# Weighted values per head in its own half of the output partitions, and the attention carry split in two fp32r terms

**Trace summary.** One profiled execution on the slowest core, in us unless ns is written; L12 is line 12 of the kernel. 1 busy time (PEld: TensorE's weight loads), 2 busy tenths in 40 slices (PEclk: granted clock), 3 DMA queues, 4 the chain that ended last, 5 costly groups with the idle time before them and its releaser, 6 DMA issues.

```text
span 282.8 us, 3857 instructions; the slowest of 8 cores (280.0 to 282.8 us)
## 1 busy us (share of the span) xinstructions
PE 273.5 (97%) x1424; PEld 228.6 (81%) x1424; DVE 178.8 (63%) x243; ACT 175.8 (62%) x250; POOL 30.8 (11%) x48
## 2 busy tenths in 40 slices
PE   8899999999999999999999999999999999999991
PEld 3688888689999999998878875678888888888880
DVE  3468316176821332246766956799899987978973
ACT  3475777565121452337465775668998696887852
POOL 5000000010013223322111230000000000000000
PEclk9999999999999979999999999999999999999997
DMA  6999989379602200024400189999999999999501
GB/s 164 278 314 315 322 279 317 123 218 279 248 0 74 76 0 2 0 74 159 141 0 2 46 249 345 330 355 342 316 359 341 344 341 341 316 331 340 213 0 74
DMA packets 17074, 59.18 MB, mean 209 GB/s; under 512 B 2320, under 2 KB 2448, under 8 KB 17056
## 3 DMA queue, kind: packets, MB, share of 16 engines
q1 hardware_dynamic: 17056, 58.94, 63.2%
HBM read 58.41 MB, written 0.52 MB: 208 GB/s over the span
## 4 chain that ended last, share of the span: by engine, by line
PE 91%; DMA 3%; DVE 2%; ACT 2%; issue 0%; ACTq 0%; DVEq 0%
PE psum L1096 19%; PE psum L1258 16%; PE psum L1235 16%; PE psum L997 14%; PE psum L1125 5%; PE psum L1163 4%; PE psum L1091 3%; PE psum L1139 3%; PE psum L1150 3%; PE psum L1181 2%; DMA x_raw<-xt 2%; PE psum L1045 2%; PE psum L1029 1%; DMA head<-head 1%; PE psum L1246 1%; PE psum L1092 1%
## 5 line engine op out<-in xcount | busy, mean ns | idle before, releaser
L721 DVE TENSOR_TENSOR rc_lo<-raw,rc_hi 128x1024 fp32r<-128x1024 f32 x49 | 57.0, 1219 | 7.7 <-ACT rc_hi L531 7.7
L721 DVE TENSOR_TENSOR rb_lo<-raw,rb_hi 128x1024 fp32r<-128x1024 f32 x39 | 46.6, 1220 | 19.7 <-ACT rb_hi L531 19.3
L1096 PE MATMUL psum<-xt_hl,rb_hi 128*128 128x352 f32 (+2 forms) x224 | 52.4, 320 | 0.3 <-DVE kf L798 0.3
L531 ACT ACTIVATE rc_hi<-raw 128x1024 fp32r<-128x1024 f32 x49 | 48.3, 1048 | 0.2 <-DMA raw<-w_all 0.2
L531 ACT ACTIVATE rb_hi<-raw 128x1024 fp32r<-128x1024 f32 x39 | 39.9, 1051 | 11.7 <-PE psum L1096 9.5
L1096 PEld LDWEIGHTS psum<-xt_hl,rb_hi 128*128 128x128 f32 x224 | 38.4, 191 | 0.5 <-issue 0.4
L997 PE MATMUL psum<-wv_hi,xt_hl 128*128 128x512 f32 x112 | 35.1, 393 | 0.9 <-DVE xt_hl L738 0.9
L1096 PE MATMUL psum<-xt_hl,rb_lo 128*128 128x352 f32 (+2 forms) x112 | 35.5, 317 | 0.0
L997 PEld LDWEIGHTS psum<-wv_hi,xt_hl 128*128 128x128 f32 x112 | 21.1, 188 | 6.0 <-issue 1.3
L997 PE MATMUL psum<-wv_lo,xt_hl 128*128 128x512 f32 x56 | 21.9, 392 | 0.0
L1096 PEld LDWEIGHTS psum<-xt_hl,rb_lo 128*128 128x128 f32 x112 | 21.3, 190 | 0.0
(11 more groups left out here) (190 smaller groups left out, 524.2 us busy)
## 6 DMA issues: line engine op xcount, KB each, us to landing
raw<-w_all SPq DMA_DIRECT2D x91, 512.0 KB, 11.6
row<-x_rows SPq DMA_DIRECT2D x9, 512.0 KB, 6.4
x_raw<-xt SPq DMA_DIRECT2D x7, 520.0 KB, 11.1
x_tok<-x_rows SPq DMA_DIRECT2D x1, 512.0 KB, 4.9
g_final_b<-g_final SPq DMA_DIRECT2D x1, 512.0 KB, 11.1
out<-o_buf SPq DMA_DIRECT2D x2, 256.0 KB, 2.2
head<-head SPq DMA_DIRECT2D x1, 396.0 KB, 3.7
x_raw<-xt SPq DMA_DIRECT2D x1, 256.0 KB, 5.0
```

Of the source, the lines that this page charges most:

```text
L531: nc.scalar.activation(parts(n)[0], raw[raw_slot(n)][:], ACT.Copy).then_inc(hi_done, 1)
L721: nc.vector.tensor_tensor(lo, raw[raw_slot(n)][:], hi.bitcast(F32), ALU.subtract).then_inc(lo_done, 1)
L1096: ins = nc.tensor.matmul(dst, w, x, start=(k == 0 and i == 0), stop=(k == KT - 1 and i == len(passes) - 1))
```

**Timings so far.**

| | us |
|---|---|
| median of 3 runs (lowest, highest) | 286.62 (283.55, 286.96) |
| the profiled execution | 284.52 |
| its span, slowest core (all cores 280.0 to 282.8) | 282.8 |
| TensorE busy in the span | 273.5 (97%) |
| VectorE busy | 178.8 (63%) |
| ScalarE busy | 175.8 (62%) |
| GpSimd busy | 30.8 (11%) |
| TensorE's share of the chain that ended last | 91% |

**Computes.**

```python
z = jnp.einsum("bhqd,bhkd->bhqk", qb, kb) * scale
mask = jnp.arange(end)[None, :] < jnp.arange(start, end)[:, None]
log_keep = jnp.where(mask, jax.nn.log_sigmoid(-z), 0.0)
between = lax.cumsum(log_keep, axis=3, reverse=True) - log_keep
a = jnp.where(mask, jnp.exp(jax.nn.log_sigmoid(z) + between), 0.0)
outs.append(jnp.einsum("bhqk,bhkd->bhqd", a, v[:, :, :end]))
```

**Patch.** Three things change. In `weigh`, each matmul becomes two, one per head: 64 value columns, that head's query columns, and its own 64 output partitions. In the first group the carry is split by VectorE into `l_hi` and `l_lo` (fp32r), which two fp32r matmuls add in place of one fp32 matmul; in the second group the carry stays as it was. The two groups now share one buffer of running sums, which GpSimd sets to zero between them. The new semaphores' declaration is left out.

```diff
@@ -138,7 +138,9 @@
     sp_lo = at("sp_lo", [P, 2, BANK], F32R, o + 12288)
     q_tok = at("q_tok", [P, ATTN], F32, o + 16384)
     a_buf = at("a_buf", [P, 2, BANK], F32, o + 16384)
-    later = at("later", [P, 2, 2, 2, PW], F32, o + 20480)
+    later = at("later", [P, 2, 2, PW], F32, o + 20480)
+    l_hi = at("l_hi", [P, 2, PW], F32R, o + 24576)
+    l_lo = at("l_lo", [P, 2, PW], F32R, o + 26624)
 
     ht_hi = at("ht_hi", [P, KT, P], F32R, o)
     ht_lo = at("ht_lo", [P, KT, P], F32R, o + 4096)
@@ -496,15 +499,19 @@
                     o = 2 * OWN * b
                     src = sp[:, t % Z_RING, offset(t, b):offset(t, b) + 2 * width(b)].rearrange("p (a n) -> p a n", a=2)
                     if i == 0:
-                        pool.wait_ge(later_zero, 1)
+                        if t == NT:
+                            pool.wait_ge(s_ready, NT)
+                            nc.gpsimd.memset(later[:], 0.0).then_inc(later_zero, 1)
+                        pool.wait_ge(later_zero, g + 1)
                         pool.wait_ge(sp_made, t + 1)
                         if n:
                             pool.wait_ge(later_added, g * (NT - 1) + n)
                             pool.wait_ge(s_ready, t)
+                            pool.wait_ge(l_lo_made, min(t, NT) - 1)
                     else:
                         pool.wait_ge(pool_step, steps[0])
-                    old = later[:, g, n % 2 if i == 0 else (n + 1) % 2, :, o:PW]
-                    ins = nc.gpsimd.tensor_tensor(later[:, g, (n + 1) % 2, :, o:PW], old, src, ALU.add)
+                    old = later[:, n % 2 if i == 0 else (n + 1) % 2, :, o:PW]
+                    ins = nc.gpsimd.tensor_tensor(later[:, (n + 1) % 2, :, o:PW], old, src, ALU.add)
                     if i < len(TILES[t % NT]) - 1:
                         link(ins)
                     else:
@@ -894,6 +901,14 @@
                 nc.vector.tensor_copy(s_parts[0], v).then_inc(sp_hi_made, 1)
                 dve.wait_ge(sp_hi_made, t + 1)
                 nc.vector.tensor_tensor(s_parts[1], v, s_parts[0].bitcast(F32), ALU.subtract).then_inc(sp_split, 1)
+                if t:
+                    o = 2 * OWN * (TILES[t][0] + 1)
+                    sums = later[:, t % 2, :, o:PW]
+                    dve.wait_ge(later_added, t)
+                    dve.wait_ge(s_ready, t)
+                    nc.vector.tensor_copy(l_hi[:, :, o:PW], sums).then_inc(l_hi_made, 1)
+                    dve.wait_ge(l_hi_made, t)
+                    nc.vector.tensor_tensor(l_lo[:, :, o:PW], sums, l_hi[:, :, o:PW].bitcast(F32), ALU.subtract).then_inc(l_lo_made, 1)
 
             def features_lo(g):
                 for j in range(2):
@@ -1145,11 +1160,16 @@
                                 ins = nc.tensor.matmul(both(z, t, b)[:, :, width(b) - width(b2):], one,
                                                        both(s, t, b2), start=False, stop=True, skip_group_check=True)
                 if t % NT:
-                    pe.wait_ge(later_added, t // NT * (NT - 1) + t % NT)
                     n = PW - 2 * OWN * (blocks[0] + 1)
-                    ins = nc.tensor.matmul(both(z, t, blocks[0])[:, :, width(blocks[0]) - n:], neg_one[:, 0:m].bitcast(F32),
-                                           later[:, t // NT, t % NT % 2, :, PW - n:], start=False, stop=True,
-                                           skip_group_check=True)
+                    if t < NT:
+                        pe.wait_ge(l_lo_made, t)
+                        ones_of, sums_of = neg_one[:, 0:m], (l_hi, l_lo)
+                    else:
+                        pe.wait_ge(later_added, t - 1)
+                        ones_of, sums_of = neg_one[:, 0:m].bitcast(F32), (later[:, t % NT % 2],)
+                    for s in sums_of:
+                        ins = nc.tensor.matmul(both(z, t, blocks[0])[:, :, width(blocks[0]) - n:], ones_of, s[:, :, PW - n:],
+                                               start=False, stop=True, skip_group_check=True)
                 ins.then_inc(s_ready, 1)
 
             def weigh(t):
@@ -1160,10 +1180,12 @@
                 for b in TILES[t % NT]:
                     for a in range(2):
                         p = 2 * g + a
-                        ins = nc.tensor.matmul(psum[:, Y_BANK, (a + 1) * PW - width(b):(a + 1) * PW],
-                                               v_all[0:rows(b), b + 1, p * P:(p + 1) * P], piece(a_buf[:, t % 2, :], t, b, a),
-                                               start=(t % NT == 0 and b == TILES[0][0] and a == 0), stop=(b < 0),
-                                               skip_group_check=True)
+                        y = psum[:, Y_BANK, (a + 1) * PW - width(b):(a + 1) * PW].rearrange("p (c j t) -> p j c t", j=2, t=OWN)
+                        weight = piece(a_buf[:, t % 2, :], t, b, a).rearrange("p (c j t) -> p j c t", j=2, t=OWN)
+                        for j in range(2):
+                            ins = nc.tensor.matmul(y[HD * j:HD * (j + 1), j], v_all[0:rows(b), b + 1, p * P + HD * j:p * P + HD * (j + 1)],
+                                                   weight[:, j], start=(t % NT == 0 and b == TILES[0][0] and a == 0), stop=(b < 0),
+                                                   skip_group_check=True)
                 ins.then_inc(a_used, 1)
 
             def mix_out(k, n):
```

More of the change, by code:

```diff
@@ L365, in trunk @@
         later_zero, later_added, sp_hi_made = sem("later_zero"), sem("later_added"), sem("sp_hi_made")
+        l_hi_made, l_lo_made = sem("l_hi_made"), sem("l_lo_made")
         s_ready, a_made, a_used = sem("s_ready"), sem("a_made"), sem("a_used")
```

**Estimate beforehand.** The prediction took TensorE's queue to bound the kernel from about 115 to 178 us. Its terms, 286.6 - 0.7 - 3.3 - 1.8 + 0.3, gave 281.1 us, range 276.8 to 285.6 us.

**Effect.** Run time went down by 0.97%.

The changed kernel takes 282.7 us (median of 20 runs); the kernel before took 285.61 us in the same comparison. The ratio is 0.9903, 95% interval 0.9878 to 0.9927: about 1% faster. Some executions are slow, with cores at a lower granted clock (one of the changed kernel's 20 took 304.06 us); the ratios and intervals leave these out, the medians don't. The profiled execution took 282.94 us, with a span of 281.2 us on its slowest core.

A forecast was written before the change was run, and what follows sets the result against it.

The forecast's parts named there:

- stage: Where the change acts, about 115 to 178 us: TensorE busy almost without a gap, so time taken from its queue leaves the kernel.
- the two sources of the gain: TensorE's queue: weighing 0.7 us off plus 3.3 us for overlap, and first group's carry 1.8 us off.
- Carry: First group's six fp32 carries, about 3.6 us: in hi and lo each pass streams in half the time, 1.8 us off.
- Weighing: Both groups' weighing, 11.7 us: narrow passes cost the same, 256-column sets 0.88 instead of 1.06 us, 0.7 off; overlap 3.3 more.
- an overlap of the two heads: Weighing: passes in different array halves may run at the same time, up to half the rest goes; 3.3 us counted.
- Load floor: Narrow weighing passes: a 64-column weight load holds TensorE's queue 0.055 us, so 24 passes cost 1.3 us, as before.
- VectorE: Carry split: copy 0.36 us and subtract 0.56 us at 384 columns, about 0.95 us more per step; has room, 0.3 us added.
- The other side: Weighing's 144 smaller passes still cost 0.11 us each, 15.8 instead of 11.7 us; VectorE's waits add 2 us: about 290 us.

**Why the prediction was partly right.**

The forecast was 281.1 us, 5.5 us less, in a range of 276.8 to 285.6 us; 282.7 us came out, 2.9 us less. Direction, stage and the two sources of the gain were right. The weighing was mis-sized, since the cost of its ends was put at nothing, and the loss to VectorE did not come. The forecast also started from 286.6 us, where the kernel before took 285.61 us in the comparison: that put the forecast time 1.0 us higher and so, by chance, nearer to the result.

**The main cause.** The kernel got faster because TensorE, busy almost without a gap in the attention steps, had 3.2 us less to do there (69.89 us before, 66.66 us after, the same on all eight cores), and the later stages moved up with it. Half is the carry: with the new weighing taken back and the carry split alone, the steps took 68.14 us, 1.75 us less. Half is the weighing: with the old carry and the new weighing alone they took 68.28 us, 1.61 us less.

**Carry, forecast 1.8 us off.** It measured 1.75 us, all in the six steps that use the split carry. One fp32r pass takes little more than half the time of an fp32 pass of the same width (119 ns and 216 ns from start to start at 256 columns), and six fp32 carries of two passes become six of two fp32r passes: on the carry's own line that is 1.60 us (3.65 us before, 2.05 us after).

**Weighing, forecast 4.0 us off: this step failed.** The forecast took 0.7 us for the widest blocks and 3.3 us for an overlap of the two heads, and priced nothing for going into and out of the 64-column matmuls. Measured with the new weighing alone, 1.61 us. The 4.0 us themselves came out on the weighing's own line, from its first pass to its last 3.80 us; the 3.3 us in them had been picked from a span of 0 to about 5.5 us, so that agreement is in part luck. The two ends took more than half of it back, 0.93 us on the way in and 1.34 us on the way out, over the 14 weighings:
- The overlap is real. The two heads' passes start 7 ns apart, in pairs 58 ns (16 to 48 columns) to 109 ns (128 columns) apart. When each weighing was done in two visits (unbroken runs of weighing passes between full-width matmuls), and each visit was made to hold one head only instead of one head pair, the steps took 4.3 us longer with the same number of passes. The Trainium skill, "TensorE: Matmul & The Clock Gate", Part 3, says that tiles of the array run concurrently, columns too, each further tile adding about 4 ns. The trace agrees that they run beside each other; the starts are 7 ns apart here.
- Each visit costs. Before the first 64-column pass about 0.1 us goes by (362 ns where the carry pass before it streams for 269 ns), the first pair takes 0.02 to 0.05 us extra, and the last pass holds the next full-width matmul for 163 ns where its columns take 62 ns. In the same place the old full-width weighing (160 columns) lost nothing on the way in, and its last pass held the next matmul for 28 ns. With 13 of the weighings split in two visits of the same passes, a further visit made its step 0.28 to 0.37 us longer where no new wait fell in, and the kernel took 5.6 us longer than the changed one.

So where 12 narrow passes become 24, the weighing wins 0.3 us; in between, 64 to 96 columns a head, it wins nothing or loses up to 0.16 us; at 112 columns it wins 0.03 us and at the widest 0.28 to 0.47 us. There the overlap saves most, 0.37 us from first pass to last, and the old kernel had costly ends too: in these four places the carry ahead has only 16 weight columns, or the weighing itself only 16 rows, and the old first pass came 40 to 99 ns late, the second 104 ns late. The forecast took the price of a weighing from its own line in the chain, which does not show what its ends cost the matmuls around it. Why the ends cost this is open; the runs show only its size.

**Load floor, forecast 0.055 us for a load of 64 columns.** Measured. Single narrow passes started 58 ns apart where they had no partner, and the load itself took 136 ns, between the 94 and 190 ns of before. Weight loads of the kernel after:

```profile
L1186 PEld LDWEIGHTS psum<-a_buf,v_all 128*64 128x64 f32 x128 | 5.2, 136 | 4.5 <-issue 4.3
```

**VectorE, forecast 0.95 us more a step at 384 columns and 0.3 us lost.** The work was mis-sized (its parts, 0.36 and 0.56 us, add up to 0.92 us), the loss too: it took 1.74 us (0.36 us copy, 1.38 us subtract), and TensorE waited for none of it. When pairs of steps were weighed in one visit (9 visits in place of 14), which let TensorE run further ahead, a wait of 0.4 us for this very subtraction appeared: little room is left.

**The other side, about 290 us.** It asked for 0.11 us in each of the 144 smaller passes and 2 us of waiting for VectorE (with the carry's 1.8 us off these terms add up to 290.9 us). With a partner two narrow passes took 58 ns together, and without one 58 ns each; no wait for VectorE came.

**What to carry to other kernels.**

Price a change of matmul shape by the length of the whole step, start of one stage to start of the next, and not by the duration on its own line: here the line said 4.0 us and the steps 1.6 us. Matmuls that write different halves of the output partitions ran beside each other where they stood at most four passes apart in the queue, but each visit of half-width matmuls among full-width ones cost about 0.3 us, so put many of them into one visit, and leave alone a visit of eight passes of 64 to 96 columns (doing the weighings of two steps in one visit took 0.3 us off in three of five places). Before another engine is given work to spare TensorE, look at what runs beside that work.

**What the runs showed of the hardware.**

With all of head 0's passes put ahead of head 1's in each weighing (steps of 67.70 us against 66.66 us), TensorE paired passes for different output halves that stood four places apart in the queue, with three passes of the same half between them (starts 5 to 14 ns apart), so that a later pass started ahead of earlier ones. Of twelve passes of one half followed by twelve of the other only four found a partner: at five places apart none did. It had not been expected to reach that far.

VectorE's subtraction of the carry took far longer than the same subtraction of softplus, 557 ns at 384 columns. The kernel after, VectorE, 110 to 160 us, by form:

```profile
L911 DVE TENSOR_TENSOR l_lo<-later,l_hi 128x448 fp32r<-128x448 f32 x1 | 1.6, 1592 | 0.0
L911 DVE TENSOR_TENSOR l_lo<-later,l_hi 128x384 fp32r<-128x384 f32 x1 | 1.4, 1383 | 0.0
...
L911 DVE TENSOR_TENSOR l_lo<-later,l_hi 128x512 fp32r<-128x512 f32 x1 | 0.7, 693 | 0.0
```

At 384 columns it took 1383 ns, but at 512 columns, in the last step of the group, only 693 ns. The timelines of VectorE and GpSimd, 137.0 to 139.4 us, show the difference:

```profile
137.98 0.39 DVE L909 CAST l_hi<-later 128x448 fp32r<-128x448 f32 x1
138.40 1.59 DVE L911 TENSOR_TENSOR l_lo<-later,l_hi 128x448 fp32r<-128x448 f32 x1
```

```profile
138.14 1.38 POOL L514 TENSOR_TENSOR later<-later,sp 128x512 f32<-128x512 f32 x1 [4.77 <-PE psum L1171]
```

GpSimd's addition began 0.26 us earlier and ended at 139.52 us; the subtraction ended 0.47 us after it, at 139.99 us. The same subtraction of softplus took 626 ns at 448 columns, so this one stood still for about 1 us (an estimate, 1592 less 626 ns). All five subtractions that met an addition (192 to 448 columns) ended 0.21 to 0.48 us after it, about 68 ns later for each 64 columns, as their durations alone would grow (557, 626 and 693 ns). The change makes the copy ahead of the subtraction wait for the end of the suffix sums, and GpSimd's addition waits for the same event, so they fall together; the last step of the group has no addition. The Trainium skill, "SBUF — State Buffer", section "SBUF: two separate sides", says that a VectorE instruction with two SBUF inputs and a GpSimd instruction that reads SBUF take one pair of ports exclusively, and that the later one blocks; the trace agrees. No run here moved the one away from the other.

The granted clock fell to its lower level for 3.4 or 6.8 us, on some cores and not on others of the same execution, with TensorE busy before it: ahead of the attention steps for 6.8 us on core 6 of the changed kernel, within them for 3.4 us on five cores of the kernel with two visits split by head pair and on one core of the one split by head. Each dip within the steps cost its core 1.5 us (73.36 against 71.89 us, 77.69 against 76.21 us), about half of the whole gain.
